# Attention stage: inverse row sums broadcast as a group of the transposes, and placement matmuls ahead of the value product

**Trace summary.** One profiled execution on the slowest core, in us unless ns is written; L12 is line 12 of the kernel. 1 busy time (PEld: TensorE's weight loads), 2 busy tenths in 40 slices (PEclk: granted clock), 3 DMA queues, 4 the chain that ended last, 5 costly groups with the idle time before them and its releaser, 6 DMA issues. The chain is left out here.

```text
span 2996.6 us, 43924 instructions
## 1 busy us (share of the span) xinstructions
PE 2598.1 (87%) x14542; PEld 1462.6 (49%) x14542; DVE 1518.8 (51%) x3765; ACT 1104.6 (37%) x2376; POOL 370.2 (12%) x415
## 2 busy tenths in 40 slices
PE   4798996858989899895889969797999899999978
PEld 0344443627878688784566634344333233333323
DVE  0256554377868877785898754584111111111116
ACT  0223222357969678793655501121111111111111
POOL 0000000201101010100132121052000000000025
PEclk7899998978999999996999989898999999999988
DMA  9422113523217021105210074216989798897867
GB/s 385 164 61 74 49 54 98 236 52 119 71 69 265 22 85 53 71 18 139 68 34 18 9 257 129 107 36 249 400 306 401 297 335 328 296 371 256 296 231 305
DMA packets 243832, 510.72 MB, mean 170 GB/s; under 512 B 24021, under 2 KB 102047, under 8 KB 236240
## 3 DMA queue, kind: packets, MB, share of 16 engines
q1 hardware_dynamic: 196388, 328.73, 31.9%
q0 software_dynamic: 28352, 126.04, 11.4%
q10 hardware_dynamic: 18932, 53.91, 4.7%
HBM read 630.82 MB, written 87.01 MB: 240 GB/s over the span
## 5 line engine op out<-in xcount | busy, mean ns | idle before, releaser
L2860 PE MATMUL routed_ex_pG<-dispatch_exWG,routed_ex_XT 128*64 128x512 f32 x2048 | 473.8, 605 | 24.2 <-DVE routed_ex_XT L2951 13.0
L2003 DVE TENSOR_REDUCE ssqc<-SQ 128x8 f32<-128x512 f32 x516 | 346.3, 683 | 126.4 <-ACT SQ L1806 113.0
L1717 PE MATMUL eK<-dWkv,LT 128*128 128x256 f32 x1032 | 318.4, 391 | 12.3 <-ACT SQ L1806 11.8
L1720 PE MATMUL eK<-WA,LT 128*128 128x272 f32 x1032 | 328.4, 400 | 0.0
L2951 DVE COPY routed_ex_XT<-routed_ex_pX 128x512 f32<-128x512 f32 x128 | 85.6, 689 | 475.3 <-PE routed_ex_pX L2847 475.2
L1806 ACT ACTIVATE SQ<-eK 128x512 f32<-128x512 f32 x516 | 292.1, 603 | 57.6 <-PE eK L1720 41.1
L549 PE MATMUL in_pp<-ada_Win,in_hT 128*128 128x512 f32 (+1 forms) x640 | 281.8, 599 | 9.8 <-ACT in_pr L463 9.8
L2860 PEld LDWEIGHTS routed_ex_pG<-dispatch_exWG,routed_ex_XT 128*64 128x64 f32 x2048 | 137.3, 138 | 272.1 <-issue 249.0
L2879 PE MATMUL routed_ex_pY<-routed_ex_WD,routed_ex_AT 128*64 128x512 f32 x1024 | 233.3, 596 | 9.7 <-DMA routed_ex_WD<-in_w_e_down 8.8
L1720 PEld LDWEIGHTS eK<-WA,LT 128*128 128x128 f32 x1032 | 201.4, 195 | 29.3 <-DVE numc L2002 0.2
L1717 PEld LDWEIGHTS eK<-dWkv,LT 128*128 128x128 f32 x1032 | 191.0, 197 | 48.0 <-ACT SQ L1806 17.0
(11 more groups left out here) (546 smaller groups left out, 3763.8 us busy)
## 6 DMA issues: line engine op xcount, KB each, us to landing
dispatch_exWG<-in_w_e_gu SPq DMA_DIRECT2D x256, 1024.0 KB
routed_ex_WD<-in_w_e_down SPq DMA_DIRECT2D x132, 1024.0 KB, 13.7
s_yblk<-routed_ex_Y ACTq DMA_DIRECT2D x64, 512.0 KB
ada_Wada<-in_w_ada SPq DMA_DIRECT2D x8, 3072.0 KB, 17.2
s_yblk<-zrows SPq DMA_DIRECT2D x15, 1024.0 KB
ada_Win<-in_w_in ACTq DMA_DIRECT2D x4, 2048.0 KB, 13.9
dispatch_exWG<-in_w_e_gu SPq DMA_DIRECT2D x4, 2048.0 KB, 19.1
s_tdT<-in_td SPq DMA_DIRECT2D x8, 832.0 KB
```

Source lines behind the costliest of these rows:

```text
L1717: pe.matmul(pK[kn % 3][:, 512 + z:512 + z + HK], key, Wkv[:, 4:8, 0:NOPE], start=True, stop=True)
L1720: pe.matmul(pK[kn % 3][:, z:z + HK + 16], key, WA[:, pr, :], start=True, stop=True).then_inc(s_KN, 1)
L2003: dve.tensor_reduce(ssqc[cg % 2][:, n - 1 - tau, :], SQ[kn % 4].rearrange("p (h d) -> p h d", h=H), AX.X, ALU.add).then_inc(s_red, 1)
L2860: m = pe.matmul(pG[u][r, :], XT[u][:, k, r], WG[2 * u + v][:, k, :], start=(k == 0), stop=(k == KD - 1))
```

**Timings so far.**

| what | value |
|---|---|
| median of 3 runs | 2995.68 us (2989.05 to 2998.66) |
| the profiled execution: its own time | 2998.66 us |
| its span in the trace | 2996.6 us |
| TensorE matmul busy | 2598.1 us (87%) |
| VectorE busy | 1518.8 us (51%) |
| ScalarE busy | 1104.6 us (37%) |
| GpSimd busy | 370.2 us (12%) |
| mean granted TensorE clock | 0.936 |

**Computes.**

```python
def mla_attend(q_nope, q_rope, k_nope, k_rope, c_kv, key_pos, q_pos, w_uv):
    s = (jnp.einsum('qhd,shd->hqs', q_nope, k_nope).astype(jnp.float32)
         + jnp.einsum('qhr,sr->hqs', q_rope, k_rope).astype(jnp.float32)) * MLA_SCALE
    s = jnp.where((key_pos[None, :] <= q_pos[:, None])[None], s, -jnp.inf)
    p = jax.nn.softmax(s, axis=-1).astype(c_kv.dtype)
    o_lat = jnp.einsum('hqs,sc->qhc', p, c_kv)
    return jnp.einsum('qhc,chv->qhv', o_lat, w_uv).reshape(q_nope.shape[0], MLA_OUT)
...
# per block of 128 queries: n_sel = 256 keys picked by the indexer, then
#   s = q_d @ k_sel * DSA_SCALE + rel_bias, masked; softmax; p @ v_sel
```

**Change tried.** The broadcast of the inverse sums of item n-1 becomes a group of its own (marked `a = -1`) at the head of the groups of item n: it is written to the next of the two transpose banks and evacuated by ScalarE in the order of the groups. The separate functions `inverse_sums` and `take_inverse` and their two semaphores go. In the value product's function the side matmuls (counts, placement, fold, turn) come ahead of the product, and one signal after the product covers both.

```diff
--- before.py
+++ after.py
@@ -879,8 +879,8 @@
     pS = [[ps(f"aS{a}{b}") for b in range(2)] for a in range(2)]
     pT = [ps("aT0"), ps("aT1")]
     pO = [ps("aO0"), ps("aO1")]
-    names = ("S", "nm", "P", "T", "evd", "eva", "O", "on", "row", "mb", "rs", "mx", "v", "fin", "bi", "inv", "inve")
-    s_S, s_nm, s_P, s_T, s_evd, s_eva, s_O, s_on, s_row, s_mb, s_rs, s_mx, s_v, s_fin, s_bi, s_inv, s_inve = (sem("at_" + n) for n in names)
+    names = ("S", "nm", "P", "T", "evd", "eva", "O", "on", "row", "mb", "rs", "mx", "v", "fin", "bi")
+    s_S, s_nm, s_P, s_T, s_evd, s_eva, s_O, s_on, s_row, s_mb, s_rs, s_mx, s_v, s_fin, s_bi = (sem("at_" + n) for n in names)
     s_q, s_out = [sem("at_q0"), sem("at_q1")], [sem("at_o0"), sem("at_o1")]
     pieces = [(0, 1), (1, 2), (2, 4), (4, 8)]
     s_kv, s_vv = ([sem(f"at_{n}{x}") for x in range(len(pieces))] for n in ("k", "v"))
@@ -890,6 +890,8 @@
     groups, gfirst = [], []
     for n in range(NI + 1):
         gfirst.append(len(groups))
+        if n:
+            groups.append((-1, 0, 1, -1))
         if n < NI:
             i = items[n][0]
             groups += [(a, b, min(4, i + 1 - b), i) for a in range(2) for b in range(0, i + 1, 4)]
@@ -1000,19 +1002,15 @@
                     a, b0, cnt, _ = groups[x]
                     if x >= 2:
                         evacuated(pe, x - 1)
-                    pe.wait_ge(s_P, n + 1)
-                    for b in range(cnt):
-                        m = pe.transpose(pT[x % 2][:, b * P:(b + 1) * P], S[n % 2][a][:, (b0 + b) * P:(b0 + b + 1) * P], c("ident"))
+                    if a < 0:
+                        pe.wait_ge(s_rs, n)
+                        for b in range(2):
+                            m = pe.matmul(pT[x % 2][64 * b:64 * b + 64, 0:P], rs[:, (n - 1) % 2, b:b + 1].to_broadcast([P, 64]), c("ident"), start=True, stop=True)
+                    else:
+                        pe.wait_ge(s_P, n + 1)
+                        for b in range(cnt):
+                            m = pe.transpose(pT[x % 2][:, b * P:(b + 1) * P], S[n % 2][a][:, (b0 + b) * P:(b0 + b + 1) * P], c("ident"))
                     m.then_inc(s_T, 1)
-
-            def inverse_sums(n):
-
-                pe.wait_ge(s_rs, n + 1)
-                if n >= 1:
-                    pe.wait_ge(s_on, n)
-                for b in range(2):
-                    m = pe.matmul(pO[(n + 1) % 2][64 * b:64 * b + 64, P:2 * P], rs[:, n % 2, b:b + 1].to_broadcast([P, 64]), c("ident"), start=True, stop=True)
-                m.then_inc(s_inv, 1)
 
             def pv(n):
                 i, g, p = items[n]
@@ -1021,20 +1019,16 @@
                     for x, (a, b) in enumerate(pieces):
                         if a == i:
                             pe.wait_ge(s_vv[x], 32)
-                for j in range(i + 1):
-                    for a in range(2):
-                        h = 2 * p + a
-                        m = pe.matmul(pO[n % 2][64 * a:64 * a + 64, 0:P], V[g][:, j, h * 64:h * 64 + 64], PT[n % 2][a][:, j, :],
-                                      start=(j == 0), stop=(j == i))
+                if n >= 2:
+                    pe.wait_ge(s_on, n - 1)
                 if n == TOTAL01:
                     pe.wait_ge(s_zc, 1)
                     pe.matmul(pO[0][:, 384:388], c("same_half"), zcnt[:, 0, :], start=True, stop=True)
-                    m = pe.matmul(pO[0][:, 388:392], c("before_half"), zcnt[:, 1, :], start=True, stop=True)
+                    pe.matmul(pO[0][:, 388:392], c("before_half"), zcnt[:, 1, :], start=True, stop=True)
                 elif n == TOTAL2:
                     pe.wait_ge(s_zc, 2)
-                    m = pe.matmul(pO[0][:, 392:396], c("before_half"), zcnt[:, 2, :], start=True, stop=True)
+                    pe.matmul(pO[0][:, 392:396], c("before_half"), zcnt[:, 2, :], start=True, stop=True)
                 elif 0 <= n - CHUNK0 < len(chunks):
-                    m.then_inc(s_O, 1)
                     k = n - CHUNK0
                     pr, z, e = chunks[k]
                     pe.wait_ge(s_zb, k + 1)
@@ -1043,14 +1037,18 @@
                         m = pe.matmul(pO[n % 2][32 * u:32 * u + 32, 256:288], zA[:, s, :],
                                       zB[:, s, :, :].rearrange("p a b -> p (a b)"), start=(s < 4), stop=(s >= e - z - 4))
                     m.then_inc(s_zm, 1)
-                    return
                 elif n == FOLD:
                     pe.wait_ge(s_zl, 1)
-                    m = pe.matmul(pO[0][0:32, 384:512], c("fold32"), zparts[:, :, :].rearrange("p n w -> p (n w)"), start=True, stop=True)
+                    pe.matmul(pO[0][0:32, 384:512], c("fold32"), zparts[:, :, :].rearrange("p n w -> p (n w)"), start=True, stop=True)
                 elif n == TURN:
                     pe.wait_ge(s_zi, 32)
                     for a in range(2):
-                        m = pe.transpose(pO[0][:, 384 + 16 * a:400 + 16 * a], zld[a], c("ident")[0:16, 0:16])
+                        pe.transpose(pO[0][:, 384 + 16 * a:400 + 16 * a], zld[a], c("ident")[0:16, 0:16])
+                for j in range(i + 1):
+                    for a in range(2):
+                        h = 2 * p + a
+                        m = pe.matmul(pO[n % 2][64 * a:64 * a + 64, 0:P], V[g][:, j, h * 64:h * 64 + 64], PT[n % 2][a][:, j, :],
+                                      start=(j == 0), stop=(j == i))
                 m.then_inc(s_O, 1)
 
             scores(0)
@@ -1059,7 +1057,6 @@
                     scores(n + 1)
                 turn(n)
                 if n:
-                    inverse_sums(n - 1)
                     pv(n - 1)
 
         def evac(eng, n, dve):
@@ -1067,9 +1064,14 @@
                 if on_dve[x] == dve:
                     a, b0, cnt, _ = groups[x]
                     eng.wait_ge(s_T, x + 1)
-                    if n >= 2:
-                        eng.wait_ge(s_O, n - 1)
-                    dst = PT[n % 2][a][:, b0:b0 + cnt, :].rearrange("p a q -> p (a q)")
+                    if a < 0:
+                        if n >= 3:
+                            eng.wait_ge(s_on, n - 2)
+                        dst = RB[(n - 1) % 2][:, :]
+                    else:
+                        if n >= 2:
+                            eng.wait_ge(s_O, n - 1)
+                        dst = PT[n % 2][a][:, b0:b0 + cnt, :].rearrange("p a q -> p (a q)")
                     if dve:
                         eng.tensor_copy(dst, pT[x % 2][:, 0:cnt * P]).then_inc(s_evd, 1)
                     else:
@@ -1093,17 +1095,9 @@
                     m = act.activation(S[n % 2][a][:, 0:w], S[n % 2][a][:, 0:w], ACT.Exp, bias=mx[:, n % 2, a:a + 1],
                                        accum_out=sm[:, n % 2, a:a + 1])
                 m.then_inc(s_P, 1)
-            def take_inverse(n):
-                act.wait_ge(s_inv, n + 1)
-                if n >= 2:
-                    act.wait_ge(s_on, n - 1)
-                act.activation(RB[n % 2][:, :], pO[(n + 1) % 2][:, P:2 * P], ACT.Copy).then_inc(s_inve, 1)
-
             exps(0)
             for n in range(NI + 1):
                 evac(act, n, False)
-                if n:
-                    take_inverse(n - 1)
                 if n + 1 < NI:
                     exps(n + 1)
 
@@ -1161,7 +1155,7 @@
 
                 dve.wait_ge(s_P, n + 1)
                 if n >= 2:
-                    dve.wait_ge(s_inv, n - 1)
+                    dve.wait_ge(s_T, gfirst[n])
                 dve.reciprocal(rs[:, n % 2, :], sm[:, n % 2, :]).then_inc(s_rs, 1)
 
             def page_rows():
@@ -1240,10 +1234,8 @@
             def norm(n):
                 i, g, p = items[n]
                 dve.wait_ge(s_O, n + 1)
-                if 0 <= n - CHUNK0 < len(chunks):
-                    dve.wait_ge(s_zm, n - CHUNK0 + 1)
                 read_sums(n)
-                dve.wait_ge(s_inve, n + 1)
+                evacuated(dve, gfirst[n + 1] + 1)
                 if g == 0 and p == 0 and i >= 2:
                     dve.wait_ge(s_out[i % 2], 16 * (i // 2))
                 dve.tensor_tensor(O[i % 2][:, 4 * g + p, :], pO[n % 2][:, 0:P], RB[n % 2][:, :], ALU.mult).then_inc(s_on, 1)
```

**Outcome.** Change in run time: +1.0%.

The changed kernel took 3026.7 us (median of 4 runs, 3021.57 to 3031.03) beside 2993.36 us for the kernel before; the ratio is 1.0105, with a 95% interval of 1.009 to 1.0121. That is slower by 33 us between the medians and by 31 us by the ratio, clear of the forecast range of 2990 to 3014 us.

What follows compares the result with a forecast made beforehand. In the attention stage no engine was taken as full, TensorE and VectorE as nearly so. The broadcast's -3 us and the placement's 8 to 9 us gave +6 us on 2995.7, about 3001 us, range 2990 to 3014.

Steps and rivals of the forecast that it cites:

- The bound of 22 us: Placement matmuls ahead of the value product: items end up to 1.04 us later in the item shown, at most 22 us over 32.
- the 8 to 9 us: Placement items: the part of the at most 22 us estimated to stay, much being absorbed by VectorE waits and GpSimd's rows.
- the ten items from which the bound was taken: Items with placement from 1500 to 1560 us, read as losing up to 0 to 1.26 us, about 0.7 us each.
- a gain of 3 us: Broadcast ahead of the transposes: shorter ScalarE and TensorE waits, against one more group in two banks, together -3 us.
- The cost of one more group in two banks: Transpose banks at the short query blocks: the extra group can cost some tenths of a microsecond an item.

**Why the prediction was wrong.**

**The main cause.** The changed kernel was 1.05% slower, about 31 us, and its two halves cost about as much each. The larger one, though by less than the scatter of the runs can tell, is the move of the placement matmuls ahead of the value product: TensorE now waits for GpSimd's rows while a product that is ready stands behind it. Moving only those matmuls made the kernel 22 us slower (ratio 1.007), and lengthened the 32 items with placement from 198.0 to 216.7 us. With operands for the placement that are always there, the changed kernel got 16.4 of the 19.0 us lost in these items back. The other half, the broadcast ahead of the transposes, made the kernel 19.5 us slower by itself (1.0059), where a gain was forecast.

**The bound of 22 us held; the 8 to 9 us that were to stay of it were too few.** The prediction found the wait for the rows, added it up from the timeline to at most 22 us, and then held that only 8 to 9 us would stay, since VectorE would hide a delay and TensorE, once late, would find the rows there. In the 32 items the move cost 18.7 us alone, and 14.3 us on top of the early broadcast. In the ten items from which the bound was taken, at most 7 us were added up and 6.0 were lost with the placement alone moved, lower clock and all. Three things were missed:

- It is a loop. VectorE takes the output of an item before it builds the next one-hot rows. In the kernel before it already waited for the placement there; the change puts the value product into the same loop. A late product makes VectorE late (over the 32 items its waits ahead of the sums of the placement rose from 9.9 to 23.4 us), so GpSimd's rows are late again. The delay was absorbed in part only: with the placement alone moved, TensorE waited 17.5 us for the rows in 14 of the 32 items, where it had waited 5.5 us in 7, and found them there in the other 18.
- The clock fell near the long waits of TensorE. In the changed kernel a pause of 2.46 us ended at 1514.88 us with the granted clock at 0.50 (1.2 GHz), and it stayed there for some 6 us more; the product behind it took 1.98 us instead of 1.04, and that item 7.47 instead of 5.40. The 32 items had 13.7 us at the lower level, none before, and none when the placement's operands were always there. At half speed this is at most 7 of the 19 us. Of the 14.3 us, then, at least 7.5 are the wait itself, beside the 8 to 9 that were forecast; the clock was put at nothing in the forecast.
- The new order has one more short gap between weight loads of different shapes, 0.17 us an item. An item without any wait took 6.41 us instead of 6.27, up to 4.8 us over the 32 items. The early broadcast brings such a gap as well, and the two together only one, which fits 18.7 and 4.8 us alone and 19.0 together.

**The broadcast ahead of the transposes was taken for a gain of 3 us and cost 13 to 20 us by itself.** Moved there in its old bank, with nothing else changed, it made the kernel 13 us slower (ratio 1.0039); as a group in the transpose banks, 19.5 us (1.0059). The prediction looked at which waits it would take away, and they did shrink (TensorE's for the exponentials from 2.5 to 0.9 us). It left out two prices:

- The matmul was next to a product with weights of the same 128x64 shape. Between transposes (128x128) on one side and scores on the other it makes TensorE idle 0.17 us more before a weight load, and an item of the last query block took 6.62 us instead of 6.47. With the matmuls written 128 columns wide the gap before the transposes was gone. At the lower clock these gaps are 0.33 us. In the 32 items with placement the early broadcast alone cost 4.8 us; in the eight items ahead of them nothing (28.9 us with it and without). The Trainium skill, in "TensorEngine Tiling (Array Packing)", section Tiling Modes, states that changing the tiling mode drains TensorE. The trace agrees in part: the 0.17 us stand at each change between 128x128 and 128x64, and there is no gap where the product's 128x64 loads follow the placement's 128x32.
- In the first items TensorE is the limit while the clock is low (busy 16.00 of 16 us in the changed kernel), and with the early broadcast the clock rose later. The kernel before had the clock at 0.58 from 1412 to 1428 us and 0.96 in the next 16; the changed one at 0.50 and 0.54. Both in three windows, before and then after (window, us, busy us and count of TensorE, weight loads, VectorE, ScalarE and GpSimd, then the granted clock, the DMA share and GB/s):

```profile
1412.00:1428.00 16.00, 15.61 (x81) 10.49 (x80) 11.00 (x59) 9.02 (x40) 4.51 (x1) 0.58 1.09 237
1428.00:1444.00 16.00, 12.91 (x119) 8.81 (x117) 13.51 (x58) 10.53 (x38) 0.00 (x0) 0.96 0.47 100
1444.00:1460.00 16.00, 13.99 (x86) 9.12 (x86) 12.62 (x44) 8.39 (x27) 4.53 (x1) 0.83 0.24 66
```

```profile
1412.00:1428.00 16.00, 16.00 (x70) 8.26 (x68) 9.75 (x53) 7.42 (x32) 4.51 (x1) 0.50 1.09 252
1428.00:1444.00 16.00, 16.00 (x79) 9.57 (x78) 7.17 (x33) 7.67 (x28) 0.00 (x0) 0.54 0.27 59
1444.00:1460.00 16.00, 14.15 (x96) 7.98 (x96) 13.69 (x57) 9.78 (x32) 1.77 (x1) 0.89 0.18 43
```

With the broadcast early in its old bank everywhere, items 0 to 15 took 56.1 us in the profile and the kernel 13.2 us more than before; with those first items in their old order they took 44.2 us and the kernel 7.5 us more. The order in those items is thus a cause of the loss, and in these profiles the clock rose later with it (0.75 from 1428 to 1444 us instead of 1.00). How it acts on the clock is not shown. From 1400 to 1425 us, with the clock at 0.50 in all three, TensorE had 109 matmuls and 13.99 us of weight loads in the changed kernel, 115 and 14.50 us with the broadcast early in its old bank, and 113 and 16.08 us in the kernel before, so the number of matmuls does not set the late ones apart. With early broadcasts 128 columns wide the clock was at 1.00 from 1412 us on. The Trainium skill, in "TensorE: Matmul & The Clock Gate", Part 1, says that the throttled state is the default and activity releases it. The trace agrees as far as it goes: the clock was at 0.50 when the stage began and rose while TensorE worked.

**The cost of one more group in two banks** was seen in the prediction as some tenths at the short query blocks, and that is its size: at the lower clock items 2 to 4 took 2.83 us with the group and 2.60 without it. It was set off against a gain that did not show in the time.

**What stays open.** With the broadcast early in its old bank, keeping the old order in the first 16 items saved 5.7 us in the timed runs and 12 us in the profiles; so the moment at which the clock rises seems to vary between executions, and the trace of one of them gives its size only roughly. Why the order of the first items moves that moment is not known. The two halves cost 22 and 19.5 us alone and 33 together. In the placement items the shared gap fits the overlap of 4.5 us, though no run took the gap away; for the rest it wasn't followed further. What the lower clock cost in the placement items is a bound from its duration and was not measured apart from the waits.

**What to carry to other kernels.**

When work that waits for another engine is moved in front of work that is ready, follow the wait all the way round: if the engine that ends the wait has to take the delayed result before it starts the next input, the delay can come round again, and its own idle time is a poor reserve. Keep such work last in the item and signal the ready result first. And before moving a small matmul on TensorE, look at the shapes of its neighbours and at the granted clock of the stretch: one more gap of 0.17 us an item came to 4.8 us in 32 items here, where the wait for exponentials that it shortened fell by 1.6 us, and in a stretch with a low clock the loss can be larger.

**What the runs showed of the hardware that was not expected.**

The granted clock of TensorE fell to 1.2 GHz in the middle of a busy stretch, close to short pauses: in the changed kernel near pauses of 2.46, 1.41 and 1.29 us, for some 7, 3.4 and 3.4 us, and with the placement alone moved near pauses of 2.39 and 2.46 us, for some 7 and 3.4 us. Pauses of 1.60 and 1.44 us in the kernel before, 1.51 us in the changed one and 1.83 and 1.41 us with the placement alone moved went without a fall, so the length of the one pause alone does not decide it. Weight loads that change between 128x128 and 128x64 have an idle 0.17 us before them at 2.4 GHz and 0.33 us at 1.2 GHz; 128x64 loads behind 128x32 ones have none, and neither have loads of equal shape that follow each other without a wait. The times of many items agree between profiles of different kernels to 0.02 us where their order is the same (6.62, 6.62 and 6.63 us for item 60 in three kernels with the early broadcast), so that a difference of 0.15 us in one item can be read.
